# The last 256 tokens of a PEER layer: all experts by matrix products and a table of picks, in place of gathered rows

## What was changed

Step 4 gathers nothing. Its 256 tokens go through all 16384 experts in 128 chunks of 128. A hidden chunk is the product of a streamed chunk of u, laid out turned on the host, with the tokens' normed x (128 experts x 256 tokens), and gelu is taken of all of it. For each token a product of two one-hot tables, one of them times the pick's weight, gives a 128 x 64 table of weights of half of the experts, and VectorE multiplies the hidden values by it. Then each chunk of v is streamed and multiplied with the weighed hidden values into 256 x 1024 sums. Of step 3's 128 pairs, 106 are spread over the front of step 4 and 22 over the hidden chunks. Step 4 no longer stores x, stores and reloads its normed x, or builds indices. kv, W, xnT and qT become one buffer that later holds half of the hidden values; eight of the row buffers hold the other half, and three serve as six buffers of the stream. The schedule lengths of the new places stand in the table: 7.2 for four hidden chunks, 5.1 for two with their table.

```diff
-    return out + ranks[0] + ranks[1]
+    r = ranks[0] + ranks[1]
+    for j in range(U_GROUPS):
+        out += r[j:j + 1] + [("DU", n, j)]
+    out += [("PT", n, 0), ("PT", n, 1)]
+    out += [("DG", n, b) for b in range(BATCHES)]
+    out += [("DV", n, b) for b in range(BATCHES)]
+    return out
+
+
+CHUNKS = NKEY
+HALF_CHUNKS = CHUNKS // 2
+U_GROUP = 4
+U_GROUPS = HALF_CHUNKS // U_GROUP
+BATCH = 8
+BATCHES = T // BATCH
+STREAMS = 6
+STREAM_ROWS = STREAMS // 2
+H_ROWS = HALF_CHUNKS * T // (2 * D)
...
+FRONT_PAIRS = 106
+LAST_PICK = ("DG", STEPS, 15)
+EXP_AFTER = (4, 10)
...
+    dense = places.index(("DU", STEPS, 0))
+    last = places.index(LAST_PICK) + 1
+    counts = [NT * PAIRS] * (GSTEPS - 1) + [FRONT_PAIRS, NT * PAIRS - FRONT_PAIRS, 0]
...
+STREAM_FROM = 2 * (int(SINCE["WQ", STEPS, 3]) - 2)
+H_AT = [int(SINCE["DG", STEPS, BATCHES * r // H_ROWS]) for r in range(H_ROWS)]
+H_FROM = [2 * (at - 3) if at < NT * PAIRS * GSTEPS else GATHERS for at in H_AT]
...
-    if n == STEPS:
-        return [*range(ROWS, ROWS + EXTRA), *range(ROWS)]
+    if g >= STREAM_FROM:
+        return [r for r in range(H_ROWS) if g < H_FROM[r]]
...
+        wide_buf = sb("wide_buf", [P, HALF_CHUNKS * T])
+        kv = wide_buf[:, 0:8192].rearrange("p (g a b) -> p g a b", g=SEQ // P, a=2)
+        W = wide_buf[:, 8192:8192 + W_SLOTS * W_WIDTH].rearrange("p (s w) -> p s w", w=W_WIDTH)
+        xnT = wide_buf[:, 13312:13312 + KC * T].rearrange("p (k t) -> p k t", t=T)
+        qT = wide_buf[:, 15360:15360 + DA_H * T].rearrange("p (h t) -> p h t", t=T)
...
+        hidden = [wide_buf[:, :].rearrange("p (c t) -> p c t", t=T),
+                  rowbuf[:, 0:H_ROWS, :].rearrange("p r d -> p (r d)").rearrange("p (c t) -> p c t", t=T)]
+        stream = [rowbuf[:, H_ROWS + i // 2, i % 2 * D:(i % 2 + 1) * D] for i in range(STREAMS)]
+        hot2 = area(3072, 2, BATCH, NKEY)
+        hot1 = area(5120, 2, BATCH, HALF_CHUNKS)
+        found_0 = state[:, 0:3, :].rearrange("p a b -> p (a b)").rearrange("p (a h k) -> p a h k", a=3, k=TOPK)
...
+                if n == STEPS:
+                    load_blocks(("WQ", n, 3))
+                    continue
...
+            for i in range(2 * CHUNKS):
+                if i < STREAMS:
+                    if i % 2 == 0:
+                        sp.wait_ge(rows_added, row_released(H_ROWS + i // 2))
+                elif i - STREAMS < CHUNKS:
+                    sp.wait_ge(hidden_full, i - STREAMS + 1)
+                else:
+                    sp.wait_ge(v_used, i - STREAMS - CHUNKS + 1)
+                src = a["u_turned"][i] if i < CHUNKS else a["peer_uv"][(i - CHUNKS) * P:(i - CHUNKS + 1) * P, D:2 * D]
+                sp.dma_start(stream[i % STREAMS], src).then_inc(stream_in[i % STREAMS], 16)
+            for t in range(NT):
+                sp.wait_ge(last_ready, t + 1)
+                sp.dma_start(y_tiles[NT * GSTEPS + t], xs[:, t, :]).then_inc(last_out, 16)
+            sp.wait_ge(last_out, 16 * NT)
...
+            def streamed(i):
+
+                pe.wait_ge(stream_in[i % STREAMS], 16 * (i // STREAMS + 1))
+                return stream[i % STREAMS]
+
+            def hide(c):
+
+                u = streamed(c).rearrange("p (k e) -> p k e", e=P)
+                if c >= 4 and c % 2 == 0:
+                    pe.wait_ge(hidden_done, c // 2 - 1)
+                for k in range(KC):
+                    mm = pe.matmul(ps_hidden[:, c % 4, :], u[:, k, :], xn2T[:, k, :], start=k == 0, stop=k == KC - 1)
+                mm.then_inc(hidden_full, 1)
+
+            def tabulate(b):
+
+                pe.wait_ge(hot_ready, b + 1)
+                if b >= 2:
+                    pe.wait_ge(weighed, b - 1)
+                for i in range(BATCH):
+                    mm = pe.matmul(ps_table[:, b % 2, i, :], hot2[:, b % 2, i, :], hot1[:, b % 2, i, :], start=True, stop=True)
+                mm.then_inc(table_full, 1)
+
+            def sum_up(c):
+
+                v = streamed(CHUNKS + c)
+                h = hidden[c // HALF_CHUNKS][:, c % HALF_CHUNKS, :]
+                for t in range(NT):
+                    for hf in range(2):
+                        mm = pe.matmul(ps_out[t][:, hf * HALF:(hf + 1) * HALF], h[:, t * P:(t + 1) * P], v[:, hf * HALF:(hf + 1) * HALF],
+                                       start=c == 0, stop=c == CHUNKS - 1)
+                    if c == CHUNKS - 1:
+                        mm.then_inc(dense_full, 1)
+                if c < CHUNKS - 1:
+                    mm.then_inc(v_used, 1)
+
+            def dense():
+                n = STEPS
+                pe.wait_ge(*evacuated(("WQ", n, 3)))
+                for j in range(U_GROUPS):
+                    picks.upto(("DU", n, j))
+                    for i in range(U_GROUP):
+                        hide(U_GROUP * j + i)
+                pe.wait_ge(*evacuated(("SC", n, 3)))
+                for t in range(NT):
+                    pe.wait_ge(picks_found, t + 1)
+                    for w in range(3):
+                        mm = pe.transpose(ps_turned[:, t, w * P:(w + 1) * P], found_in(t)[:, w, :], ident)
+                    mm.then_inc(turned_full, 1)
+                pe.wait_ge(*evacuated(("SC", n, 2)))
+                for b in range(BATCHES):
+                    picks.upto(("DG", n, b))
+                    if ("DG", n, b - 1) == LAST_PICK:
+                        catch_up(GSTEPS)
+                    tabulate(b)
+                    hide(HALF_CHUNKS + 2 * b)
+                    hide(HALF_CHUNKS + 2 * b + 1)
+                pe.wait_ge(weighed, BATCHES)
+                pe.wait_ge(hidden_done, CHUNKS // 2)
+                pe.wait_ge(turned_out, NT)
+                for b in range(BATCHES):
+                    sum_up(2 * b)
+                    sum_up(2 * b + 1)
+                    tabulate(BATCHES + b)
+                pe.wait_ge(weighed, 2 * BATCHES)
+                for c in range(HALF_CHUNKS, CHUNKS):
+                    sum_up(c)
...
-            picks.upto(("R", STEPS, 1, RANKS - 2))
-            catch_up(STEPS - 1)
-            picks.rest()
-            catch_up(STEPS)
+            dense()
...
+            def hidden_gelu(c):
+                act.wait_ge(hidden_full, c + 2)
+                at = c % HALF_CHUNKS
+                act.activation(hidden[c // HALF_CHUNKS][:, at:at + 2, :], ps_hidden[:, c % 4:c % 4 + 2, :], ACT.Gelu).then_inc(hidden_done, 1)
...
+                result = found_0 if n == STEPS and t == 0 else bf[:, 2:5, :, :]
...
+                    part(5)
+                    dve.wait_ge(sm_exp, NT * (n - 1) + t + 1)
+                    after(dve.tensor_reduce(bf[:, 6, :, 0], bf[:, 4, :, :], AX, ALU.add))
+                    after(dve.reciprocal(bf[:, 6, :, 1], bf[:, 6, :, 0]))
+                    dve.tensor_tensor(result[:, 2, :, :], bf[:, 4, :, :], wide(bf[:, 6, :, 1].unsqueeze(2), HEADS, TOPK), ALU.mult).then_inc(picks_found, 1)
+                    dve.wait_ge(picks_found, t + 1)
+                    return
...
+            def make_hot(b):
+
+                if b >= 2:
+                    dve.wait_ge(table_full, b - 1)
+                half, tok = b // BATCHES, slice(b % BATCHES * BATCH, (b % BATCHES + 1) * BATCH)
+                first, second, weight = (pT[:, w, tok].unsqueeze(2) for w in range(3))
+                codes = count[:, half * HALF_CHUNKS:(half + 1) * HALF_CHUNKS]
+                one, two = hot1[:, b % 2, :, :], hot2[:, b % 2, :, :]
+                after(dve.tensor_tensor(one, wide(codes.unsqueeze(1), BATCH, HALF_CHUNKS), wide(first, BATCH, HALF_CHUNKS), ALU.is_equal))
+                dve.tensor_tensor(two, wide(count.unsqueeze(1), BATCH, NKEY), wide(second, BATCH, NKEY), ALU.is_equal)
+                dve.tensor_tensor(one, one, wide(weight, BATCH, HALF_CHUNKS), ALU.mult).then_inc(hot_ready, 1)
+
+            def weigh_hidden(b):
+
+                dve.wait_ge(table_full, b + 1)
+                half, tok = b // BATCHES, slice(b % BATCHES * BATCH, (b % BATCHES + 1) * BATCH)
+                h = hidden[half][:, :, tok].rearrange("p c t -> p t c")
+                dve.tensor_tensor(h, ps_table[:, b % 2, :, :], h, ALU.mult).then_inc(weighed, 1)
...
+            dve.wait_ge(turned_out, NT)
+            make_hot(0)
+            for b in range(2 * BATCHES):
+                if b < BATCHES:
+                    picks.upto(("DG", STEPS, b))
+                if b + 1 < 2 * BATCHES:
+                    make_hot(b + 1)
+                if b % BATCHES == 0:
+                    dve.wait_ge(hidden_done, HALF_CHUNKS // 2 * (b // BATCHES + 1))
+                weigh_hidden(b)
+                if ("DG", STEPS, b - 1) == LAST_PICK:
+                    finish(GSTEPS, 1)
+            for t in range(NT):
+                dve.wait_ge(dense_full, t + 1)
+                dve.tensor_tensor(xs[:, t, :], ps_out[t][:, :], xs[:, t, :], ALU.add).then_inc(last_ready, 1)
...
+        "u_turned": np.asarray(peer_u)[0].reshape(NKEY, NKEY, KC, P).transpose(0, 3, 2, 1).reshape(NKEY, P, D),
```

(152 more changed lines are left out.)

## The program it belongs to

```
def _peer(xn, w_q, sub_keys, expert_u, expert_v):
    ...
        best_s, best_j = lax.top_k(cand_s.reshape(T, H, K * K), K)      # K = 16 picks, H = 8 heads
        idx = jnp.take_along_axis(cand_i.reshape(T, H, K * K), best_j, axis=-1)
        g = jax.nn.softmax(best_s, axis=-1)
        u = expert_u[idx]                                               # 128 * 128 = 16384 experts
        v = expert_v[idx]
        act = jax.nn.gelu(jnp.einsum('thkd,td->thk', u, xb).astype(jnp.float32), approximate=False)
        return jnp.einsum('thk,thkd->td', (g * act).astype(xb.dtype), v)
```

## Baseline

| | |
|---|---|
| time, median of 3 runs | 3625.23 us (3624.71 to 3625.99) |
| span of the profiled execution | 3632.4 us |
| PE busy | 2841.3 us (78%) |
| VectorE (DVE) busy | 2218.7 us (61%) |
| ScalarE (ACT) busy | 694.2 us (19%) |
| software DMA queue (gathers) | 1078.00 MB, 72.4% of 16 engines' span |
| hardware DMA queues | 224.01 MB, 16.8% |

### Its profile

One profiled execution on the slowest core, in us unless ns is written; L12 is line 12 of the kernel. 1 busy time (PEld: TensorE's weight loads), 2 busy tenths in 40 slices (PEclk: granted clock), 3 DMA queues, 4 the chain that ended last, 5 costly groups with the idle time before them and its releaser, 6 DMA issues.

```text
span 3632.4 us, 31956 instructions
## 1 busy us (share of the span) xinstructions
PE 2841.3 (78%) x11208; PEld 1447.1 (40%) x11208; DVE 2218.7 (61%) x5619; ACT 694.2 (19%) x1257; POOL 1164.0 (32%) x1036
## 2 busy tenths in 40 slices
PE   8889867799987867899988767899987645555555
PEld 3567632356644313446635213455544311111111
DVE  1231276875545896875555886775554996666665
ACT  2220113621111114521111114522111000000000
POOL 0000013443332343443323243343332355444442
PEclk9999987899998988999998879899999877777777
DMA  5324559999999999999999999999999889999998
GB/s 169 105 95 151 174 200 377 377 406 424 418 425 357 388 374 372 384 421 421 418 417 371 381 368 380 364 380 425 419 425 401 370 342 400 427 427 420 427 426 338
DMA packets 212016, 1304.05 MB, mean 359 GB/s; under 512 B 25216, under 2 KB 25744, under 8 KB 80272
## 3 DMA queue, kind: packets, MB, share of 16 engines
q0 software_dynamic: 148608, 1078.00, 72.4%
q1 hardware_dynamic: 63248, 224.01, 16.8%
HBM read 1288.28 MB, written 13.63 MB: 358 GB/s over the span
## 4 chain that ended last, share of the span: by engine, by line
PE 47%; DMA 23%; DVE 22%; ACT 5%; issue 4%; SPq 0%; POOL 0%; POOLq 0%; DVEq 0%; ACTq 0%
PE bank L681 13%; PE acc L930 12%; PE bank L667 10%; DMA rowbuf<-in_peer_uv,idx 10%; DMA kv<-in_peer_uv,idx 7%; DVE rowbuf L1608 7%; PE bank L890 4%; DVE arena L1484 2%; DVE diag L1618 2%; DMA x<-arena 2%; DMA W<-in_w_blocks 2%; DMA W<-in_peer_uv,idx 2%; DVE arena L1481 2%; PE bank L815 1%; DVE arena L1490 1%
## 5 line engine op out<-in xcount | busy, mean ns | idle before, releaser
L632 POOL DMA_INDIRECT rowbuf<-in_peer_uv,idx x884 | 1006.1, 1138 | 2224.9 <-PE acc L930 1560.6
L930 PE MATMUL acc<-rowbuf,diag 128*64 128x512 f32 x3536 | 1066.1, 700 | 413.9 <-DVE diag L1618 403.0
L1608 DVE CUSTOM_DVE_ANT_0 rowbuf<-rowbuf,xr 128x1024 f32<-128x1024 f32 x884 | 1060.1, 1222 | 304.5 <-DMA rowbuf<-in_peer_uv,idx 303.9
L930 PEld LDWEIGHTS acc<-rowbuf,diag 128*64 128x64 f32 x3536 | 257.1, 153 | 1031.3 <-DVE diag L1618 550.4
L1205 ACT ACTIVATE acts<-dots 128x2 f32<-128x2 f32 x512 | 104.1, 203 | 2265.2 <-DVE dots L1608 2185.5
L1618 DVE TENSOR_SCALAR diag<-consts,acts,gw 128x64 f32<-128x64 f32 x1024 | 287.2, 347 | 298.6 <-ACT acts L1205 137.1
L681 PE MATMUL bank<-xnT,W 128*128 128x256 f32 x1600 | 367.9, 386 | 0.0
L667 PE MATMUL bank<-W,xnT 128*128 128x512 f32 x736 | 338.4, 610 | 0.5 <-ACT kv L985 0.5
L681 PEld LDWEIGHTS bank<-xnT,W 128*128 128x128 f32 x1600 | 301.4, 192 | 87.7 <-issue 48.7
L681 PE MATMUL bank<-arena,W 128*128 128x256 f32 x1024 | 248.7, 402 | 61.3 <-DMA W<-in_w_blocks 60.2
L930 PE MATMUL acc<-kv,diag 128*64 128x512 f32 x440 | 191.7, 747 | 75.6 <-DVE diag L1618 75.6
(11 more groups left out here) (190 smaller groups left out, 2343.2 us busy)
## 6 DMA issues: line engine op xcount, KB each, us to landing
W<-in_w_blocks SPq DMA_DIRECT2D x360, 512.0 KB
rowbuf<-in_peer_uv,idx POOLq DMA_INDIRECT x884
xs<-in_x SPq DMA_DIRECT2D x16, 512.0 KB, 10.2
xr<-x SPq DMA_DIRECT2D x32, 256.0 KB
out_y<-xs SPq DMA_DIRECT2D x8, 512.0 KB
x<-arena SPq DMA_DIRECT2D x8, 512.0 KB, 25.7
out_y<-xr POOLq DMA_DIRECT2D x8, 512.0 KB, 18.0
xs<-memory SPq DMA_DIRECT2D x3, 1024.0 KB
```

The source lines that it names most:

```text
L632: pool.indirect_dma_start(rows[SLOT[g]], None, a["peer_uv"], bass.IndirectOffsetOnAxis(ap=idx[:, at // NB, at % NB:at % NB + 1], axis=0)). ...
L930: mm = pe.matmul(acc[HP * j:HP * (j + 1), h * HALF:(h + 1) * HALF], diag[:, c % DIAGS, j, :], v[:, D + h * HALF:D + (h + 1) * HALF], start ...
L1608: dve.tensor_tensor_reduce(out=u, in0=u, in1=xr[:, t, j, :], scale=1.0, scalar=0.0, op0=ALU.mult, op1=ALU.add, accum_out=dots[:, c % QS, j ...
```

## Timing with the edit

Slower: a run takes 8.9% more time than it did.

The changed kernel takes 3950.26 us (median of four runs, 3947.86 to 3955.99), the kernel before 3625.61 us beside it. The ratio is 1.0891, 95% interval 1.0875 to 1.0908: 325 us slower. The forecast was slower, 3843 us with a range that ended at 3905, so the direction held and the size did not.

The account below looks back on a forecast made before the run. DMA was taken to bound the old kernel from about 3000 us, PE the changed one: 2837 - 50 + 1055 + 8 for the last store = 3850 us of span, about 3843 us measured, between 3785 and 3905.

Parts of the forecast that it names:

- That TensorE would set the end: Replaced stretch to the end: PE sets the end, with 1020 us of products at full clock, taken as 1055 us.
- VectorE's one-hots stay under TensorE's pace: Stretch that replaces step 4's gathers: VectorE makes the one-hots no slower than PE uses them; no size given.
- The two large terms: Step 4's products over all experts: 128 hidden chunks at 442 us and 128 output chunks at another 442 us.
- the moment at which the new stretch begins: Last score products of step 4 in the kernel before: put at 2837 us, leaving 795 us to be replaced.
- The gain in the front: Front of step 4: 106 pairs instead of 112 and no store and reload of x2 give back about 50 us.
- The table products: Step 4's weight tables: 512 small products of 64 columns take 64 to 128 us, say 95.
- The waits: New stretch: granted clock of 0.97 and a wait for VectorE's ranking at the first pairs raise 1020 to 1055 us.
- a conversion: End of the sum: 3850 us on the span taken as about 3843 us by the clock of the runs.

## Afterwards

### Why the time was missed though the direction was right

**The main cause of the slowdown.** For the last 256 tokens the kernel before makes 256 gathers of 1 MB each. With that work left out it takes 3001.6 us, so the gathers and the work on their rows cost 622 us. They ran at a DMA share of 1.01 (427 GB/s) with TensorE busy for 112 of 200 us. The change puts in their place 1024 products of 128x256, 512 of 128x512 and 512 small ones of 64 columns, which cost 447, 443 and about 114 us by the chain (the work that ended last, followed back from the end of the span), with about 43 us for the pairs beside them: 1004 us of new products against 622 us. What it gives back is above all that the products start at 2870 us, beside step 4's ranking, where the kernel without that work runs to 3000 us. Everything that the change adds, less what it gives back, is 949 us over that same floor, and 949 less 622 is 327 us, the measured 325 but for 2 us by which two medians of the kernel before differ. Cutting products alone gives time back, in one run each: half of the output products was worth 207 us (3742.9 us), seven of eight table products 86.5 us (3863.7 us), half of the hidden products 162 us (3788.5 us). To read every expert moves half of the bytes of 256 gathers, but every expert is multiplied with every token, and TensorE is the engine that pays. What the change would take with cheaper products as a whole was not run.

The price per product can be reckoned too. The page "FP8 and Floating Point Precision" of the Trainium skill, section "TensorE Precision Notes", has true float32 as four passes through the array. The chain's 0.866 us for a product of 512 columns (221.71 us for 256 of them) agrees: as an estimate from the four passes, with one column in a cycle, 2048 columns at the upper clock level of 2.4 GHz are 0.853 us.

**That TensorE would set the end: right.** It is idle 18 us of 1076 in the new stretch, at a granted clock of 1.00 in most of it. The stream of all experts was no limit: with no gathers beside it, it ran at about 128 GB/s, and at 266 GB/s when half of the output products went, still with TensorE busy 98.67 of 100 us. That VectorE's one-hots stay under TensorE's pace held as well, except in the batches that have gathered pairs beside them (16 us of waits).

**The two large terms: right.** 442 us was forecast for each set of large products; the chain has 447 and 443 us. The row of six products of 512 columns in 5.35 us is 0.89 us each and not the 0.86 that was taken from half as many columns, but a long unbroken run of them came to 0.866 us.

**The step that failed: the moment at which the new stretch begins.** I took 2837 us as the end of step 4's last score product before the change. There are four sets of score products, and that was the second. The chain of the kernel before has a later one further down, which I did not use:

```profile
2835.39 2.00 PE bank L909 x16
...
2878.96 2.30 PE bank L909 x16
```

The timeline of TensorE has the second, the third and the fourth set:

```profile
2835.32 2.05 PE L909 MATMUL bank<-keysT,arena 128*128 128x128 f32 x16
...
2860.90 2.05 PE L909 MATMUL bank<-keysT,arena 128*128 128x128 f32 x16
...
2878.89 2.36 PE L909 MATMUL bank<-keysT,arena 128*128 128x128 f32 x16
```

The fourth ends at 2881.2 us. That is 44 us later, the largest part of the 107 us by which the forecast fell short, and it made the replaced stretch 795 us long where it was 751.

**The gain in the front: a little too high.** About 50 us was forecast from six pairs fewer and no store and reload of x2, the normed x. The last score product ends at 2841.3 us now, 40 us earlier than before. The last output projection ends 13.5 us earlier (2722.4 us against 2735.9), and the other 26.5 us lie behind it: the idle time ahead of the query products was 4.02 and 9.18 us for weights and is 1.31 us now, the first products behind those waits took 4 us more than their steady price, and the wait for a pair just before the last scores was 10.46 us and is 2.95 us.

**The table products: too low.** 95 us was forecast, halfway between the price of 128 columns and half of it; they took 1.73 to 2.0 us for eight, about 114 us in all. A product with 64 columns cost as much as one with 128: a record of the table products took 279 ns on average and one of the score products, with 128 columns, 281 ns.

**The waits: too low.** 35 us were allowed, some 32 of them for a granted clock of 0.97 and the rest for a wait at the first pairs. The sizes were the other way round. The trace has 29 us between the last score product and the first hidden one, of which 22 us are idle, where TensorE waits for two pairs whose diagonals VectorE makes only after it has sorted scores, then 18 us in the stretch, nearly all of it in the batches that have both a table and a pair, and about 10 us more for products at the lower clock behind those waits (the granted clock of the whole stretch is 0.99). Together it is 57 us, 22 or 23 more than allowed. The waits in those batches go when no pair is left beside the hidden chunks: 16.0 us became 1.6 us in that run. These four, 44, 10, 19 and 23 us, with some 5 us for switches between kinds of products, make up the 100 us of span that the forecast lacked. The other 7 of the 107 us are a conversion: the forecast took them off the span to get to a measured time, but the changed kernel's span of 3950.6 us belongs to a measured 3952.5 us.

**The pairs beside the products.** With all 128 pairs in the front the kernel took 3957.7 us, so where the 22 pairs are put, in the front or beside the hidden chunks, moves about 75 us from one stretch to the other and leaves the time the same within the measurement.

### What to carry to other kernels

Price a switch from gathered rows to all rows by the engine that gets the work, not by bytes saved: here a stream of half the bytes replaced the gathers and still lost, since 256 tokens against 16384 experts are 890 us of large float32 products against 622 us of gathers. As an estimate, it would begin to pay when all of its products together (1004 us) cost less than about two thirds of this. That supposes that each microsecond saved comes off the time; of the half of the hidden products only 162 of some 224 us did. And before a stretch is counted from an event in a trace, count the event's repetitions in the code (here four sets of scores) and find the last of them in the trace; a chain shows only those on the path, here two of the last three.

### What the hardware showed that was not expected

- A product of 128x128 by 64 columns cost 0.216 us in a steady run (1.73 us for eight), no less than half of 256 columns at 0.435 us (6.96 us for sixteen). So nothing was gained here by 64 moving columns in place of 128. The weight loads of these products, 127.0 us busy for 1024 records, are as long as the products themselves at 126.9 us; that they are the reason was not tested.
- Six buffers of 512 KB kept TensorE fed at 266 GB/s, with half of the output products left out, and the loads of v took 4.5 us from issue to landing there (median). In the changed kernel it is 3.6 us, against 17.03 us for one load of the same size before the change, while the gathers filled the DMA. Only with half of the hidden products and gathers beside the stream did TensorE wait for it, 9.6 us in all at a DMA share of 0.99.
- From 3100 to 3300 us of the kernel before, the gathers moved 427 GB/s at a DMA share of 1.01. The Trainium skill, page "HBM Reference", section "Specifications (TRN2)", puts a core that streams alone at about 425 GB/s, bounded by its 16 DMA engines, and the trace agrees.
- VectorE's one-hot comparison of 512 elements took 0.687 us and that of 1024 took 1.225 us. The Trainium skill, page "VectorE: DVE Perf Modes", section "The TRN2 errata", gives 0.691 us for a float32 tensor_tensor add on 512 elements, and its formula, of 151 cycles beside one for each element at 0.96 GHz, gives an estimate of 1.224 us for 1024; the trace agrees within 1%.
